# Tile 0's norms and its whole in-projection of the second mixer moved inside the last retrieval layer, with eight weight chunks loaded twice

## The chip, the cores and the metric

The kernel is one program on one core of a Trainium2 chip, float32 throughout. The metric is its time on the device in microseconds: 2351.18 us as the median of three runs (2349.12 to 2351.82). The work is done by TensorE (PE: matmuls and transposes, into the eight PSUM banks), VectorE (DVE), ScalarE (ACT), GpSimd (POOL, which here issues the gathers) and SyncE (SP, which issues the weight loads). 16 DMA engines carry both kinds of transfers.

## What is computed

256 tokens of width 1024 pass through two transformer blocks with a retrieval layer each, then through a third block with a hybrid mixer and a mixture of experts. The change touches the end of the second retrieval layer and the start of the hybrid mixer:

```python
def peer_ffn(h, w_q, sub_keys, down, up):      # retrieval; 8 heads, 16 picks each
    ...                                        # scores, top 16, idx and gate
    u = jnp.take(down, idx, axis=0)
    act = jax.nn.gelu(jnp.einsum('thkd,td->thk', u, xb))
    v = jnp.take(up, idx, axis=0)
    return jnp.einsum('thk,thkd->td', gate * act, v)

x = x + g2 * peer_ffn(h2, ...)                 # second block
x = rms_norm(x, final_g)
u = rms_norm_2(x, g_mix)                       # third block
z = u @ w_in                                   # 1024 x 4904, split into 15 parts
y_a = nsa_attention(...) @ w_proj_nsa          # compressed, selected, window
y_b = gla_attention(...) @ w_proj_gla
h = x + (sigmoid(m_a) * y_a + sigmoid(m_b) * y_b) @ w_out
h = h + hier_moe(rms_norm_2(h, g_ffn), ...)    # 32 experts
```

## The kernel before

The tokens lie in two **tiles** of 128, tile 0 and tile 1, one token a partition. A retrieval layer makes 128 picks a token, so 256 picks in all, tile 0's first; the rows "down" and "up" of an expert lie side by side in memory. A pick is one indirect DMA issued by GpSimd: 128 rows of 2048 floats (1 MB) into one of eight slots, four in `G_arena` (arena) and four in two slots of the weight ring lent to the gathers (ring). The picks are counted in **blocks** of 16 (`g` from 0 to 15; tile 1's are 8 to 15) and in **groups** of two (`j` from 0 to 127, eight a block). For each pick DVE multiplies the gathered down row with the token and sums (`down`, L1484), ACT applies gelu and gate and makes two diagonal matrices (`weigh`, L899 to L908), and PE multiplies these with the up rows, eight matmuls a group into banks 0 to 3 (L2359). With that the slot is free, and GpSimd issues the next gather into it.

Other work is written by hand between the groups: the queries of later heads, the selection steps, and in the second layer what tile 0 needs next: its experts are added to x (`add_experts(0)`, after block 9), the norms `nf1` (with `final_g`) and `nmix` (with `g_mix`) follow in blocks 11 to 15, and its transposes come in the last block. Everything is in program order on each engine; semaphores order the engines among themselves. The weights come through a ring of four slots of 2 MB (`stream` lists the loads and the semaphore that frees each slot). SP issues them in the order of the program, so a load whose slot is not free holds up the loads behind it.

The mixer's in-projection is z = u @ w_in, in ten **chunks** of up to 512 columns (chunk 9 has 296), two tiles each: z(c, t) is chunk c of tile t, eight matmuls over the 1024 inputs, into a bank that ACT then copies to `z` (`z_out`). Before the change SP waits for the layer's last gather, then loads chunk 1, chunk 0, chunk 2 and so on. PE runs z(1,0) and z(0,0) while DVE and ACT make the norms of tile 1, then tile 1's transposes and z(1,1), z(0,1). The other sixteen tiles of z stand one or two at a time among the steps of the compressed attention (L2430 to L2519), the selected and window attention (`scores2`, `turns2`, `values2`; L2471 to L2510) and the gated linear attention. There DVE turns the queries and keys (`rope2`, L1619 to L1624), makes the softmaxes (L1689 to L1736) and the decays, and ACT does exponentials and copies out of PSUM.

`z` lies over the start of the arena: tile 0's half where the modulation rows 0 to 4 are, tile 1's half over the gather slots and what lies behind.

Of the kernel before, what the change touches and what calls it, by code (L numbers as in the profile page):

```python
# [86 lines left out]
Z_TILES = [(1, 0), (0, 0), (1, 1), (0, 1)] + [(c, t) for c in Z_ORDER[2:] for t in range(NT)]  # L87
Z_BANK = (4, 5, 6, 7, 4, 5, 6, 7) + 8 * (6,) + (4, 5, 2, 3)


def z_tiles_to(c):

    return Z_TILES.index((c, NT - 1)) + 1

# [31 lines left out]
TOTALS = [{SHADOW + 1 + c: c for c in range(10)}, {SHADOW + 3: 10, SHADOW + 4: 11}]  # L126
# [105 lines left out]
def program(nc, a, out):  # L232

    ctx = ExitStack()
    with ctx:
# [108 lines left out]

        class Temps:
# [84 lines left out]
        stream("in2", [dealt("w_in_2", c) for c in Z_ORDER[0:2]], lambda i: ("pin2", i + 3))  # L430
        regain(1, 0)
        stream("in2_third", [dealt("w_in_2", c) for c in Z_ORDER[2:3]], lambda i: ("pin2", 2 * i + 6))
        stream("w1k", [dealt("cmp_w1_k_2", 0, 16)], lambda c: ("hid", 1))
        stream("w1v", [dealt("cmp_w1_v_2", 0, 16)], lambda c: ("hid", 1))
        stream("in2_fill", [dealt("w_in_2", c) for c in Z_ORDER[3:8]], lambda i: ("pin2", 2 * i + 8))
        stream("nsa", [dealt("w_proj_nsa_2", 0, 4)], lambda c: ("branch", 4))
        stream("in2_last", [dealt("w_in_2", c) for c in Z_ORDER[8:10]], lambda i: ("pin2", 2 * i + 18))
# [13 lines left out]
        def z_load(c):  # L451

            i = Z_ORDER.index(c)
            for tag, first in (("in2_last", 8), ("in2_fill", 3), ("in2_third", 2), ("in2", 0)):
                if i >= first:
                    return wat[tag] + i - first
# [122 lines left out]
        def _(sp):  # L579
# [128 lines left out]
        def _(act_):  # L708
# [125 lines left out]

            def peer(l):
# [31 lines left out]
                def row_gain_out(n):  # L867
                    if n == 0:
                        act_.wait_ge(S["idx_ready"], 18)
                    act_.wait_ge(S["row_gain"], 6 + n + 1)  # L870
                    act_.activation(gvec[:, 1 - n // 2, 512 * (n % 2):512 * (n % 2) + 512], bank[(4, 5, 6, 7)[n]][:, :],
                                    ACT.Copy).then_inc(S["row_gain_ev"], 1)
# [38 lines left out]
                for j in range(GROUPS):  # L911
# [17 lines left out]
                    if l and g == 13 and i in (2, 3, 4, 5):  # L929
                        row_gain_out(i - 2)  # L930
                    first = ("n1_1", "nf1")[l]
                    if (g, i) == (11, 0):
                        act_.wait_ge(S["x_peer"], NT * l + 1)
                        tile_sum(x, h, 0)
                    if (g, i) == (13, 0):
                        tile_root(first, 0)
                    if l and (g, i) == (14, 2):
                        act_.wait_ge(S["normed"], normed("nf1", 1))
                        tile_sum(x, h, 0)
                    if l and (g, i) == (15, 0):  # L940
# [15 lines left out]

            act_.wait_ge(S["x_peer"], 2 * NT)
# [7 lines left out]
            def z_out(*tiles):  # L965

                for n in tiles:
                    c, t = Z_TILES[n]
                    c0, width = ZC[c]
                    act_.wait_ge(S["pin2"], n + 1)  # L970
                    act_.activation(z[:, t, c0:c0 + width], bank[Z_BANK[n]][:, 0:width], ACT.Copy).then_inc(S["pin2_ev"], 1)

# [3 lines left out]
            z_out(0, 1, 2, 3)  # L976
            evac("tkc", [kdT[:, 2 * g:2 * g + 2, :] for g in range(2)],
                 [bank[g][:, :].rearrange("p (k t) -> p k t", k=2) for g in range(2)])
            z_out(4, 5)
            act_.wait_ge(S["cmp_v"], 1)  # L980
            act_.activation(H1, H1, ACT.Gelu_apprx_tanh).then_inc(S["h1_gelu"], 1)
            z_out(6)
# [4 lines left out]
            z_out(7)  # L987
# [9 lines left out]
            z_out(8)  # L997
# [37 lines left out]
            z_out(9)  # L1035
            turned2_out(0)
            z_out(10)
            turned2_out(1)
            exps2(2)
            z_out(11)  # L1040
            nsa_out(0)
            exps2(3)
            z_out(12)
            turned2_out(2)
            z_out(13)
            turned2_out(3)
            z_out(14)
            nsa_out(1)
            z_out(15)
# [20 lines left out]
            z_out(16, 17)  # L1070
# [5 lines left out]
            z_out(18, 19)  # L1076
# [57 lines left out]
        def _(v):  # L1134
# [280 lines left out]
            def peer(l):  # L1415
# [63 lines left out]
                def down(g):  # L1479
                    t, hh = g // 8, g % 8  # L1480
                    for k in range(HEAD):
# [6 lines left out]
                        if l and (g, k) == (BLOCKS - 1, 5):  # L1488
                            tile_gained("nmix", 0, h, gvec[:, 0])
# [62 lines left out]
                for g in range(BLOCKS):  # L1552
                    down(g)
                    if g == 9:
# [3 lines left out]
                    if l and g == 11:  # L1558
                        tile_mean("nf1", 0)
                    if l and g == 13:  # L1560
                        v.wait_ge(S["row_gain_ev"], 4)
                        tile_gained("nf1", 0, x, gvec[:, 1])
                    if l and g == 14:
                        tile_mean("nmix", 0)
# [17 lines left out]
            tile_gained("nf1", 1, x, gvec[:, 1])  # L1582
            tile_mean("nmix", 1)
            tile_gained("nmix", 1, h, gvec[:, 0])
# [426 lines left out]
        def _(pe):  # L2011
# [266 lines left out]

            def peer(l):
# [66 lines left out]
                for j in range(GROUPS):  # L2346
# [36 lines left out]
                    if l and (g, i) == (12, 5):  # L2383
# [22 lines left out]
            def z_tiles(*tiles):  # L2406

                for n in tiles:
                    c, t = Z_TILES[n]
                    i = z_load(c)  # L2410
                    if t == 0:
                        wait_weight(pe, i)
                    earlier = [m for m in range(n) if Z_BANK[m] == Z_BANK[n]]
                    if earlier:
                        pe.wait_ge(S["pin2_ev"], earlier[-1] + 1)
                    accumulate(bank[Z_BANK[n]][:, 0:ZC[c][1]], [(tile(hT[:, q], t), slot(i)[:, q]) for q in range(KT)]).then_inc(
                        S["pin2"], 1)

            pe.wait_ge(S["turned_ev"], turned("tmix", 2))
            pe.wait_ge(S["mod_ev"], 8 + 12)  # L2420
            z_tiles(0, 1)
# [3 lines left out]
            z_tiles(2, 3)  # L2425
# [6 lines left out]
            z_tiles(4, 5)  # L2432
# [8 lines left out]
            z_tiles(6)  # L2441
# [4 lines left out]
            pe.wait_ge(S["pin2_ev"], 6)  # L2446
# [13 lines left out]
            z_tiles(7)  # L2460
# [54 lines left out]
            z_tiles(8)  # L2515
# [6 lines left out]
            z_tiles(9)  # L2522
            pe.wait_ge(S["c_pt_ev"], NT)
            pe.wait_ge(S["pin2_ev"], 8)
            turns2(0)
            scores2(2)
            z_tiles(10)
# [3 lines left out]
            z_tiles(11)  # L2531
            values2(1)
            z_tiles(12)
            turns2(2)
            z_tiles(13)
            values2(2)
            turns2(3)
            z_tiles(14)
            values2(3)
            z_tiles(15)  # L2540
# [36 lines left out]
            pe.wait_ge(S["pin2_ev"], 16)  # L2577
# [3 lines left out]
            z_tiles(16, 17)  # L2581
# [14 lines left out]
            for i, n in enumerate(HALVES):  # L2596
                if i == 2:
                    pe.wait_ge(S["operands_ev"], operand("tkd", 2))
                if i == 4:
                    pe.wait_ge(S["pin2_ev"], 18)  # L2600
# [36 lines left out]
            z_tiles(18, 19)  # L2637
# [219 lines left out]
```

## Time and profile before

| what | value |
|---|---|
| runs | 2349.12, 2351.18, 2351.82 us |
| profiled execution, device time | 2351.76 us |
| its span, first to last instruction | 2350.0 us |
| PE busy / DVE / ACT / POOL | 77% / 49% / 27% / 25% |
| second retrieval layer's gathers | about 920 to 1574 us |
| mixer, last retrieval matmul to first expert matmul | 1581 to 1874 us |
| mixture of experts | 1874 us to the end |

The span is cut into stretches by the timeline: gathers are issued up to 1557 us, the last lands at 1574 us, and the experts' first matmul starts at 1873.5 us. The granted clock of TensorE is a share of 2.4 GHz (1.0) and takes that level or half of it; a row's number is the mean over its stretch. In the timelines a matmul in float32 is counted as two, so "x16" is one tile of z.

### The profile page before, as it was taken

How to read it: one execution, taken by the hardware profiler on the slowest of the kernel's cores; microseconds unless marked ns; L12 is line 12 of the kernel's file. 1: busy time of each engine (PE TensorE's matmuls, PEld its weight loads, DVE VectorE, ACT ScalarE, POOL GpSimd, SP SyncE). 2: the span in 40 equal slices, each digit the busy share in tenths (PEclk: the TensorE clock that was granted, in tenths of full speed). 3: DMA queues.
4: the chain of work that ended last, by engine and by line, in shares of the span. 5: the costliest groups of instructions: out<-in, count | busy, mean ns of one | idle time of the engine just before them, and what ended most of it. 6: DMA issues, size and time to landing. Idle time of an engine off the chain costs nothing.

```text
span 2350.0 us, 25585 instructions
## 1 busy us (share of the span) xinstructions
PE 1799.8 (77%) x9657; PEld 768.5 (33%) x9657; DVE 1162.3 (49%) x2865; ACT 645.8 (27%) x1813; POOL 589.4 (25%) x516
## 2 busy tenths in 40 slices
PE   7999776656555567776555555569989999999998
PEld 3455442111111125442111111114445544444443
DVE  2335766676767556766676767554534311111111
ACT  2242333332333322333332333332432210000001
POOL 0001444444444431354444444430000000000000
PEclk9999998677778889997887778779999999999999
DMA  9596999999999987999999999996313399999996
GB/s 392 224 425 266 408 420 420 419 420 418 417 407 420 410 345 316 412 420 420 420 420 420 416 417 421 416 387 256 117 57 144 152 410 427 427 428 426 428 427 263
DMA packets 98217, 861.19 MB, mean 366 GB/s; under 512 B 11406, under 2 KB 11534, under 8 KB 12844
## 3 DMA queue, kind: packets, MB, share of 16 engines
q0 software_dynamic: 73728, 536.90, 55.3%
q1 hardware_dynamic: 24364, 322.62, 33.0%
q8 instruction: 78, 1.28, 0.2%
q14 instruction: 47, 0.39, 0.0%
HBM read 858.44 MB, written 1.05 MB: 366 GB/s over the span
## 4 chain that ended last, share of the span: by engine, by line
PE 45%; DMA 36%; DVE 8%; ACT 5%; issue 3%; POOL 3%; SPq 0%; POOLq 0%; DVEq 0%; ACTq 0%
DMA arena<-in_experts,arena 28%; PE bank L2021 12%; PE bank L2711 9%; PE bank L2359 8%; DMA ring<-in_experts,arena 5%; PE bank L2757 5%; DVE arena L1484 3%; PE bank L2721 2%; POOL arena L701 2%; PE bank L2125 2%; ACT arena L908 2%; PE bank L2137 1%; DMA arena<-in_w_up 1%; PE bank L2654 1%; ACT arena L903 1%
## 5 line engine op out<-in xcount | busy, mean ns | idle before, releaser
L2359 PE MATMUL bank<-arena 64*64 64x512 f32 x2080 | 342.5, 788 | 258.7 <-ACT arena L908 258.5
L2359 PE MATMUL bank<-ring,arena 64*64 64x512 f32 x2016 | 335.8, 796 | 227.9 <-ACT arena L908 227.6
L701 POOL DMA_INDIRECT arena<-in_experts,arena x260 | 300.3, 1155 | 655.9 <-PE bank L2359 347.2
L1484 DVE SCALAR_TENSOR_TENSOR arena<-arena,h 128x1024 f32<-128x1024 f32 x260 | 320.3, 1232 | 225.6 <-DMA arena<-in_experts,arena 224.0
L1484 DVE SCALAR_TENSOR_TENSOR ring<-ring,h 128x1024 f32<-128x1024 f32 x252 | 310.0, 1230 | 210.1 <-DMA ring<-in_experts,arena 209.4
L701 POOL DMA_INDIRECT ring<-in_experts,arena x252 | 288.9, 1146 | 318.3 <-PE bank L2359 275.7
L899 ACT ACTIVATE arena<-arena 128x2 f32<-128x2 f32 x256 | 52.1, 203 | 851.8 <-DVE arena L1484 466.5
L2359 PEld LDWEIGHTS bank<-arena 64*64 64x64 f32 x2080 | 80.9, 161 | 485.9 <-ACT arena L908 373.2
L2359 PEld LDWEIGHTS bank<-ring,arena 64*64 64x64 f32 x2016 | 79.6, 164 | 465.2 <-ACT arena L908 359.7
L2711 PE MATMUL bank<-ring,arena 128*64 128x512 f32 x768 | 223.5, 593 | 1.7 <-ACT arena L1101 1.2
L908 ACT ACTIVATE arena<-const,arena 128x128 f32<-128x128 f32 x512 | 177.6, 394 | 8.4
L2021 PE MATMUL bank<-ring,hT 128*128 128x512 f32 (+2 forms) x416 | 172.7, 572 | 6.4 <-DVE arena L1755 4.8
L1980 DVE TENSOR_TENSOR arena<-arena,bank 128x512 f32<-128x512 f32 x16 | 11.0, 689 | 307.1 <-PE bank L2711 307.1
L2021 PEld LDWEIGHTS bank<-hT,ring 128*128 128x128 f32 x1024 | 121.3, 196 | 38.6 <-issue 38.6
L2021 PE MATMUL bank<-hT,ring 128*128 128x128 f32 x1024 | 129.5, 283 | 1.7 <-ACT hT L845 1.7
L903 ACT ACTIVATE arena<-arena 128x1 f32<-128x1 f32 x512 | 123.0, 287 | 8.4
L2757 PE MATMUL bank<-ring,arena 128*64 128x512 f32 x256 | 113.3, 595 | 9.1 <-DVE arena L1982 9.1
L2711 PEld LDWEIGHTS bank<-ring,arena 128*64 128x64 f32 x768 | 71.6, 137 | 145.9 <-issue 144.6
L2757 PE MATMUL bank<-arena 128*64 128x512 f32 x256 | 113.3, 596 | 0.0
L2711 PE MATMUL bank<-arena 128*64 128x512 f32 x256 | 112.8, 594 | 0.0
L2021 PEld LDWEIGHTS bank<-ring,hT 128*128 128x128 f32 x416 | 78.7, 193 | 94.3 <-issue 85.0
L1101 ACT ACTIVATE arena<-bank 128x512 f32<-128x512 f32 x32 | 17.4, 594 | 211.0 <-PE bank L2021 211.0
(430 smaller groups left out, 1829.6 us busy)
## 6 DMA issues: line engine op xcount, KB each, us to landing
ring<-in_w_gate SPq DMA_DIRECT2D x32, 2048.0 KB, 14.8
ring<-in_mod_w SPq DMA_DIRECT2D x20, 2048.0 KB, 11.5
arena<-in_w_up SPq DMA_DIRECT2D x16, 2048.0 KB, 20.9
arena<-in_w_down SPq DMA_DIRECT2D x16, 2048.0 KB, 15.9
ring<-in_w_up SPq DMA_DIRECT2D x16, 2048.0 KB, 16.3
ring<-in_w_down SPq DMA_DIRECT2D x16, 2048.0 KB, 11.5
ring<-in_w_in SPq DMA_DIRECT2D x9, 2048.0 KB, 7.3
ring<-in_peer_w_q SPq DMA_DIRECT2D x8, 2048.0 KB, 12.9
```

What stands on the lines that cost most here:

```text
L701: pool.indirect_dma_start(out=gslot(l, n), out_offset=None, in_=a["experts"], in_offset=bass.IndirectOffsetOnAxis(ap=idx_all[:, t, at:at + ...
L899: link(act_.activation(part, part, ACT.Gelu_apprx_tanh))
L903: ins = act_.activation(act[:, t, k:k + 1], act[:, t, k:k + 1], ACT.Copy, scale=gate[:, t, k:k + 1])
L908: ins = act_.activation(diag[:, PER * (j % 2) + k], ident, ACT.Copy, scale=act[:, t, at + k:at + k + 1])
L1484: ins = v.scalar_tensor_tensor(out=row, in0=row, scalar=1.0, in1=h[:, t], op0=ALU.mult, op1=ALU.mult, accum_out=act[:, t, HEAD * hh + k:HE ...
L2021: ins = pe.matmul(dst, lhsT, rhs, start=i == 0, stop=i == len(pairs) - 1)
L2125: ins = pe.matmul(bank[IN_BANK[k]][:, 0:n], tile(hT[:, q], k % 2), slot(i)[:, q], start=q == 0, stop=q == KT - 1)
L2137: ins = pe.matmul(bank[7][32 * j:32 * j + 32, :], cwin[:, 2 * j + k, 31 - r:63 - r], slot(i)[:, 2 * j + k], start=r == 0 and k == 0, stop= ...
L2359: ins = pe.matmul(bank[2 * t + r][out_rows, :], diag[own_rows, PER * (j % 2) + k, own_rows], row[own_rows, 512 * c:512 * c + 512], start=j ...
L2711: ins = pe.matmul(bank[2 + j][CAP * k:CAP * k + CAP, :], xs[:, q, CAP * k:CAP * k + CAP], w_k[3 * k + j][:, q], start=q == 0, stop=q == KT ...
L2721: ins = pe.matmul(bank[4 + 2 * t + c][:, :], selT[:, t], ysb[:, c], start=i == 0, stop=i == PAIRS - 1, skip_group_check=True)
L2757: ins = pe.matmul(bank[c][CAP * k:CAP * k + CAP, :], hsel[:, f, CAP * k:CAP * k + CAP], w_k[3 * k + 2][:, f, 512 * c:512 * c + 512], start ...
```

## The change

Tile 0's part of the mixer's in-projection, all ten chunks, is done by PE in the last retrieval layer, between the groups from j = 91 (block 11) to j = 127, a quarter of a tile (two matmuls) at a time: 40 parts over 37 groups. For that tile 0's experts are added and its two norms are made in blocks 8 to 11, and its transposes come at j = 90. SP loads chunks 2 to 9, 1 and 0 in this order during the layer, through the two ring slots that are not lent. Chunks 1 and 0 stay in their slots for tile 1. Chunks 2 to 9 are loaded a second time after the layer for tile 1, and the mixer's part of the program has only the ten tiles of tile 1, in the places of the pairs. The row gains of the two norms move from `gvec` to the place of tile 0's scores, since `gvec` still holds tile 1's. The order of the rest stays.

```diff
-Z_TILES = [(1, 0), (0, 0), (1, 1), (0, 1)] + [(c, t) for c in Z_ORDER[2:] for t in range(NT)]
-Z_BANK = (4, 5, 6, 7, 4, 5, 6, 7) + 8 * (6,) + (4, 5, 2, 3)
+Z_PRE = (2, 3, 4, 5, 6, 7, 8, 9, 1, 0)
+Z_KEPT = Z_PRE[-2:]
+Z_TILES = [(c, 0) for c in Z_PRE] + [(c, 1) for c in Z_KEPT]
+Z_TILES += [(c, t) for c in Z_ORDER[2:] for t in range(NT) if t or c not in Z_PRE]
...
+Z_PARTS = 4 * len(Z_PRE)
+Z_PART_AT = {}
+for _n in range(Z_PARTS):
+    Z_PART_AT.setdefault(91 + (127 - 91) * _n // (Z_PARTS - 1), []).append((_n // 4, _n % 4))
...
-TOTALS = [{SHADOW + 1 + c: c for c in range(10)}, {SHADOW + 3: 10, SHADOW + 4: 11}]
+TOTALS = [{SHADOW + 1 + c: c for c in range(10)}, {SHADOW + 1: 10, SHADOW + 2: 11}]
...
-        stream("in2", [dealt("w_in_2", c) for c in Z_ORDER[0:2]], lambda i: ("pin2", i + 3))
+        stream("in2_pre", [dealt("w_in_2", c) for c in Z_PRE], lambda i: ("pin2", z_tile_to(Z_PRE[i], int(Z_PRE[i] in Z_KEPT))))
...
             load_weights("wq1_last", 1)
+            load_weights("in2_pre", len(Z_PRE))
             wait_gathered(sp, 1, PICKS * NT - 1)
-            load_weights("in2", 2)
...
-                    if l and g == 13 and i in (2, 3, 4, 5):
-                        row_gain_out(i - 2)
+                    if l and g == 9 and i < 4:
+                        row_gain_out(i)
+                    if l and (g, i) == (9, 1):
+                        act_.wait_ge(S["x_peer"], NT + 1)
+                        tile_sum(x, h, 0)
...
-                    if l and (g, i) == (15, 7):
+                    if l and (g, i) == (11, 3):
                         tile_turned_out("tmix", 0)
+                    if l:
+                        for n, part in Z_PART_AT.get(j - 2, ()):
+                            if part == 3:
+                                z_out(Z_TILES[n])
...
-                        if l and (g, k) == (BLOCKS - 1, 5):
-                            tile_gained("nmix", 0, h, gvec[:, 0])
+                        if l and (g, k) == (8, 10):
+                            add_experts(0)
+                        if l and (g, k) == (9, 6):
+                            tile_mean("nf1", 0)
+                        if l and (g, k) == (9, 14):
+                            v.wait_ge(S["row_gain_ev"], 4)
+                            tile_gained("nf1", 0, x, row_gains[:, 1])
+                        if l and (g, k) == (10, 8):
+                            tile_mean("nmix", 0)
+                        if l and (g, k) == (11, 1):
+                            tile_gained("nmix", 0, h, row_gains[:, 0])
...
+            def z_part(n, part):
+                c, t = Z_TILES[n]
+                i = z_load(c, t)
+                if part == 0:
+                    wait_weight(pe, i)
+                    earlier = [m for m in range(n) if Z_BANK[m] == Z_BANK[n]]
+                    if earlier:
+                        pe.wait_ge(S["pin2_ev"], earlier[-1] + 1)
+                for q in (2 * part, 2 * part + 1):
+                    ins = pe.matmul(bank[Z_BANK[n]][:, 0:ZC[c][1]], tile(hT[:, q], t), slot(i)[:, q], start=q == 0, stop=q == KT - 1,
+                                    skip_group_check=True)
+                if part == 3:
+                    ins.then_inc(S["pin2"], 1)
...
-                    if l and (g, i) == (BLOCKS - 1, 6):
+                    if l and (g, i) == (11, 2):
                         pe.wait_ge(S["normed"], normed("nmix", 1))
                         tile_transposes(h, 0)
+                        pe.wait_ge(S["turned_ev"], turned("tmix", 2))
+                    if l:
+                        for n, part in Z_PART_AT.get(j, ()):
+                            z_part(n, part)
...
-            z_tiles(0, 1)
             pe.wait_ge(S["normed"], normed("nmix", 2))
             tile_transposes(h, 1)
             pe.wait_ge(S["turned_ev"], turned("tmix", 4))
-            z_tiles(2, 3)
+            z_tiles((1, 1), (0, 1))
...
-            z_tiles(4, 5)
+            z_tiles((2, 1))
...
-            z_tiles(6)
             pe.wait_ge(S["h1_gelu"], 1)
...
             scores2(0)
-            z_tiles(8)
             for t in range(NT):
                 pe.wait_ge(S["c_p"], NT)
```

PE at the end of the retrieval layer before: L2359 is the matmuls of a group, L2036 transposes, L2021 with `hT` tiles of z, L2430 the next step of the mixer.

```order
L2359 MATMUL bank<-ring,arena 64x512 [waits diag_made]
L2359 MATMUL bank<-ring,arena 64x512 x7
L2036 MATMUL bank<-const,h 128x128 [waits normed]
L2036 MATMUL bank<-const,h 128x128 x7
L2359 MATMUL bank<-arena 64x512 [waits diag_made]
L2359 MATMUL bank<-arena 64x512 x7
L2021 MATMUL bank<-ring,hT 128x512 [waits w_landed1,mod_ev,turned_ev]
L2021 MATMUL bank<-ring,hT 128x512 x7
L2021 MATMUL bank<-ring,hT 128x512 [waits w_landed0]
L2021 MATMUL bank<-ring,hT 128x512 x7
L2036 MATMUL bank<-const,h 128x128 [waits normed]
L2036 MATMUL bank<-const,h 128x128 x7
```

The same place after the change, where the group's matmuls are L2406, the transposes L2062 and the tiles of z L2315:

```order
L2406 MATMUL bank<-ring,arena 64x512 [waits diag_made]
L2406 MATMUL bank<-ring,arena 64x512 x7
L2315 MATMUL bank<-ring,hT 128x512 x2
L2406 MATMUL bank<-arena 64x512 [waits diag_made]
L2406 MATMUL bank<-arena 64x512 x7
L2315 MATMUL bank<-ring,hT 128x512 x2
L2062 MATMUL bank<-const,h 128x128 [waits normed]
L2062 MATMUL bank<-const,h 128x128 x7
L2315 MATMUL bank<-ring,hT 128x512 [waits w_landed1,turned_ev]
L2315 MATMUL bank<-ring,hT 128x512 x7
```

Two matmuls of z stand behind each group, and between the last group and tile 1's transposes there are two matmuls instead of two tiles.

PE in the mixer before, from the compressed attention's hidden layer (L2438) to the turned queries (L2450); L2444 turns the hidden layer and waits for ACT's gelu:

```order
L2438 MATMUL bank<-ring,arena 64x256 [waits w_landed1,w_landed2,windows]
L2438 MATMUL bank<-ring,arena 64x256 x31
L2021 MATMUL bank<-ring,hT 128x512 [waits pin2_ev,w_landed0]
L2021 MATMUL bank<-ring,hT 128x512 x7
L2444 MATMUL bank<-const,arena 128x128 [waits h1_gelu]
```

And after (L2473, L2478):

```order
L2473 MATMUL bank<-ring,arena 64x256 [waits w_landed1,w_landed2,windows]
L2473 MATMUL bank<-ring,arena 64x256 x31
L2478 MATMUL bank<-const,arena 128x128 [waits h1_gelu]
L2478 MATMUL bank<-const,arena 128x128
L2484 MATMUL bank<-const,arena 128x128 [waits rope2,pin2_ev]
```

The tile of z that stood between the hidden layer and its wait for the gelu is gone. In the same way z(4,0), z(5,0), z(6,0) and z(7,0) are gone from among the scores, turns and values of the attention.

SP's loads before, from the last queries' weights on:

```order
L590 DMA ring<-in_peer_w_q 128x4096 [waits pq] x3
L590 DMA ring<-in_w_in 128x4096 [waits pq,gathered1]
L590 DMA ring<-in_w_in 128x4096 [waits pq]
L590 DMA ring<-in_w_in 128x4096 [waits up_used]
L590 DMA ring<-in_cmp_w_k 128x4096 [waits up_used]
```

And after (the line is L607):

```order
L607 DMA ring<-in_peer_w_q 128x4096 [waits pq] x3
L607 DMA ring<-in_w_in 128x4096 [waits pq] x2
L607 DMA ring<-in_w_in 128x4096 [waits pin2] x5
L607 DMA ring<-in_w_in 128x2368 [waits pin2]
L607 DMA ring<-in_w_in 128x4096 [waits pin2] x2
L607 DMA ring<-in_w_in 128x4096 [waits up_used,gathered1]
L607 DMA ring<-in_cmp_w_k 128x4096 [waits up_used]
```

Ten loads now stand ahead of the wait for the last gather (`gathered1`), each behind the tile that frees its slot (`pin2`), and two fewer behind it.

## Rows read from the trace of the kernel before

**Rows 1.** The page's DMA share and rate in 40 slices of the span.

```profile
DMA  9596999999999987999999999996313399999996
GB/s 392 224 425 266 408 420 420 419 420 418 417 407 420 410 345 316 412 420 420 420 420 420 416 417 421 416 387 256 117 57 144 152 410 427 427 428 426 428 427 263
```

**Rows 2.** Busy time of the engines in stretches of the second layer and the mixer.

```profile
core 0: us, PE busy (x) PEld busy (x) DVE busy (x) ACT busy (x) POOL busy (x), PEclk, DMA share, GB/s
1000.00:1080.00 80.00, 64.04 (x492) 36.32 (x496) 54.54 (x131) 27.97 (x91) 40.74 (x34) 0.94 1.01 419
...
1480.00:1560.00 80.00, 47.60 (x260) 10.76 (x256) 42.65 (x70) 26.80 (x87) 37.42 (x32) 0.71 1.01 421
...
1597.10:1733.10 136.00, 133.39 (x490) 64.80 (x491) 48.80 (x126) 41.85 (x118) 0.00 (x0) 0.99 0.36 137
```

**Rows 3.** DMA in 1010:1560; queue, kind: packets, MB, share of 16 engines.

```profile
DMA packets 31626, 230.49 MB, mean 419 GB/s; under 512 B 3507, under 2 KB 3507, under 8 KB 3507
...
q0 software_dynamic: 31597, 230.13, 101.0%
```

**Rows 4.** DMA issues of the span: count, size, median us to landing.

```profile
ring<-in_w_in SPq DMA_DIRECT2D x9, 2048.0 KB, 7.3
...
arena<-in_mod_w SPq DMA_DIRECT2D x4, 2048.0 KB, 13.8
...
ring<-in_w_in SPq DMA_DIRECT2D x1, 1184.0 KB, 5.2
```

**Rows 5.** SP's waits in 1500:1875: total us, times, longest.

```profile
SPq L590 <- DMA arena<-in_experts,arena: 519.9, 1, 519.9
```

**Rows 6.** PE's timeline, 1577 to 1799: start, us, line, shapes [idle before <-releaser].

```profile
1577.02 3.64 PE L2359 MATMUL bank<-arena 64*64 64x512 f32 x16 [1.99 <-ACT arena L908]
...
1595.35 1.04 PE L2036 MATMUL bank<-const,h 128*128 128x128 f32 x8
1597.12 14.00 PE L2021 MATMUL bank<-ring,hT 128*128 128x512 f32 x32 [0.74 <-ACT hT L749]
...
1611.83 13.90 PE L2021 MATMUL bank<-ring,hT 128*128 128x512 f32 x32
...
1632.72 7.13 PE L2021 MATMUL bank<-ring,hT 128*128 128x512 f32 x16
...
1653.68 8.07 PE L2021 MATMUL bank<-ring,hT 128*128 128x512 f32 x16
...
1695.24 7.13 PE L2021 MATMUL bank<-ring,hT 128*128 128x512 f32 x16
...
1716.48 7.03 PE L2021 MATMUL bank<-ring,hT 128*128 128x512 f32 x16
...
1754.66 15.64 PE L2021 MATMUL bank<-ring,hT 128*128 128x512 f32 x32 [4.78 <-DVE arena L1755]
...
1791.01 8.14 PE L2021 MATMUL bank<-ring,hT 128*128 128x296 f32 x32
```

**Rows 7.** Timelines of DVE and ACT, the same stretch.

```profile
1589.97 1.28 DVE L1179 SCALAR_TENSOR_TENSOR h<-x,stat,gvec 128x1024 f32<-128x1024 f32 x1
...
1626.47 0.43 DVE L1619 TENSOR_TENSOR arena<-arena 128x256 f32<-128x256 f32 x1 [8.55 <-ACT arena L971]
...
1638.86 0.42 ACT L981 ACTIVATE arena<-arena 128x256 f32<-128x256 f32 x1 [11.19 <-DVE arena L1656]
...
1658.04 0.43 DVE L1708 TENSOR_TENSOR arena<-arena,const 128x256 f32<-128x256 f32 x1
...
1699.29 0.49 ACT L1009 ACTIVATE h<-h,arena 128x256 f32<-128x256 f32 x1
...
1702.91 1.08 ACT L1020 ACTIVATE arena<-bank 128x512 f32<-128x512 f32 x2
...
1716.19 1.09 ACT L1020 ACTIVATE arena<-bank 128x512 f32<-128x512 f32 x2 [0.32 <-PE bank L2489]
...
1797.65 1.22 DVE L1853 TENSOR_TENSOR arena<-arena 128x1024 f32<-128x1024 f32 x1
```

More of the change, by code:

```diff
@@ L449, in row_load, with z_load @@
             return wat["rows"] + r if r < 15 else wat["row_last"]
-        def z_load(c):
+        def z_load(c, t):
+            if c in Z_KEPT or (t == 0 and c in Z_PRE):
+                return wat["in2_pre"] + Z_PRE.index(c)
             i = Z_ORDER.index(c)
-            for tag, first in (("in2_last", 8), ("in2_fill", 3), ("in2_third", 2), ("in2", 0)):
+            for tag, first in (("in2_last", 8), ("in2_fill", 3), ("in2_third", 2)):
                 if i >= first:
@@ L833, in _, with z_out @@
             transposes_out("tcat")
+            def z_out(*tiles):
+                for c, t in tiles:
+                    n = Z_TILES.index((c, t))
+                    c0, width = ZC[c]
+                    act_.wait_ge(S["pin2"], n + 1)
+                    act_.activation(z[:, t, c0:c0 + width], bank[Z_BANK[n]][:, 0:width], ACT.Copy).then_inc(S["pin2_ev"], 1)
             def peer(l):
@@ L928, in peer @@
                         mod_total_out(TOTALS[l][g])
[L929 to L937 removed]
+                    if l == 0 and (g, i) == (11, 0):
+                        act_.wait_ge(S["x_peer"], 1)
+                        tile_sum(x, h, 0)
+                    if l == 0 and (g, i) == (13, 0):
+                        tile_root("n1_1", 0)
+                    if l and g == 9 and i < 4:
[3 more added lines that the diff above has]
+                        tile_sum(x, h, 0)
+                    if l and (g, i) == (9, 5):
+                        tile_root("nf1", 0)
+                    if l and (g, i) == (10, 2):
                         act_.wait_ge(S["normed"], normed("nf1", 1))
                         tile_sum(x, h, 0)
[L940 removed]
+                    if l and (g, i) == (10, 6):
                         tile_root("nmix", 0)
[L942 removed]
+                    if l and (g, i) == (11, 3):
                         tile_turned_out("tmix", 0)
+                    if l:
+                        for n, part in Z_PART_AT.get(j - 2, ()):
+                            if part == 3:
+                                z_out(Z_TILES[n])
                 root_table()
@@ L955, in _ @@
             peer(1)
+            for j in (GROUPS, GROUPS + 1):
+                for n, part in Z_PART_AT.get(j - 2, ()):
+                    if part == 3:
+                        z_out(Z_TILES[n])
             act_.wait_ge(S["x_peer"], 2 * NT)
@@ L963, in _ @@
             tile_turned_out("tmix", 1)
[L965 to L971, printed above, removed]
             act_.wait_ge(S["angles"], 1)
@@ L1553, in peer @@
                     down(g)
-                    if g == 9:
+                    if l == 0 and g == 9:
                         add_experts(0)
@@ L2277, in pool_bands, with z_tiles @@
                         ins.then_inc(S["operands"], 1)
+            def z_part(n, part):
[9 more added lines that the diff above has]
+                                    skip_group_check=True)
+                if part == 3:
+                    ins.then_inc(S["pin2"], 1)
+            def z_tiles(*tiles):
+                for c, t in tiles:
+                    for part in range(4):
+                        z_part(Z_TILES.index((c, t)), part)
             def peer(l):
@@ L2382, in peer @@
                             row_gain(n, n - 4)
-                    if l and (g, i) == (12, 5):
+                    if l and (g, i) == (8, 3):
                         pe.wait_ge(S["mod_ev"], 8 + 12)
@@ L2404, in _ @@
             peer(1)
[L2406 to L2420, printed above, removed]
-            z_tiles(0, 1)
             pe.wait_ge(S["normed"], normed("nmix", 2))
@@ L2459, in _ @@
             ins.then_inc(S["operands"], 1)
-            z_tiles(7)
+            z_tiles((3, 1))
             pe.wait_ge(S["cmp_v"], 2)
@@ L2580, in _ @@
             pe.wait_ge(S["ya"], 2)
-            z_tiles(16, 17)
+            z_tiles((8, 1))
             pe.wait_ge(S["gla_v"], 4)
```

72 lines of the change are left out of this document (31 added, 41 removed).

## The prediction

> **What bounds the kernel now.** I read the page's rate of the DMA engines over the span first. From the start of the second layer's gathers to their end it stands at 412 to 421 GB/s with a share of 9, the highest digit, and falls to 57 to 152 in the mixer [rows 1]. So the change moves bytes into the one stretch that has no room, and takes matmuls out of one with room on the DMA side. The windows say the same by stage: in 1480:1560 the DMA share is 1.01 while PE is busy 47.60 us of 80, DVE 42.65 and ACT 26.80; 32 gathers pass in 80 us, 2.5 us each. In the mixer, 1597 to 1733, PE is busy 133.39 of 136 us and the DMA share is 0.36 [rows 2]. The queue table shows that the gathers alone take 101.0% of the engines' time, and carry 230 MB in 550 us, 419 GB/s [rows 3]. SP has nothing to do there: it waits 519.9 us in one piece for the last gather [rows 5], so the loads can start as soon as the program lets them. Then I read the timelines of PE, DVE and ACT through the mixer side by side, to see for each tile of z what would be late if the tile were not there [rows 6, 7].
>
> **The retrieval layer: ten loads added.** Nine of 2048 KB and one of 1184 KB [rows 4], 19,616 KB or 20.09 MB. At 419 GB/s [rows 3] that is 47.9 us, and all of it on the path: no load can start before the engines are full, and whichever of the queues goes first, the last gather lands when all the bytes have. Does a second queue add rate? While the query weights were loaded beside gathers, 1000:1080, the rate was 419 as well [rows 2]. The bounds: if the engines' small dips fill up (the best slice shows 421 in this stretch, the mean of 1010 to 1560 is 419 [rows 1, 3]) and part of the drain at the end too, 44 us; if the mixture costs a little more than either kind alone, 51 us. I take 47.9.
>
> The Trainium skill, "DMA: Bandwidth & Descriptors", section "Where 436 GB/s comes from", says that for transfers between HBM and SBUF the HBM side binds, at about 358 GB/s a core. By that the loads would cost 56.1 us (an estimate from this page) and the sum below would be some 8 us higher. The trace does not agree: 419 GB/s over 550 us, and the measurement decides. What is left of such a loss is the second rival below.
>
> **What is added beside it.** PE gets 80 matmuls. Two matmuls are a quarter of a tile's 7 us [rows 6], 1.8 us a group at the full clock. A group lasted 5.0 us and will last about 6.1 (74 gathers of 2.5 us, and eight loads of 5.0 us, over 37 groups). PE is busy 47.60/16 = 3.0 us a group [rows 2]; with the quarter, at the granted clock of 0.71, 5.5 us. It fits, and a busier PE had a higher clock: in 1000:1080 it was busy 64.04 of 80 us at 0.94, with the DMA share still at 1.01 [rows 2]. So I cost it at nothing, covered by the transfers. Without this cover it is a rival below. The waits on weights: a load beside other traffic lands in about 13.8 us [rows 4], and its slot is free a tile ahead, about 22 us. ACT's ten copies of tiles come into the layer, and the norms and `add_experts(0)` into earlier blocks of it, on engines with half or more of their time free [rows 2]. The last quarter, behind the last group, delays nobody: DVE's sum waits for the group alone.
>
> **The mixer: what the ten tiles taken out buy.** 67 us of matmuls go (nine of about 7, one of 4). I follow what ends last at each place; gains add up.
>
> 1. *Tile 1's norms.* z(1,0) and z(0,0) lay beside them. DVE ends the norm at 1589.97 + 1.28 = 1591.25 [rows 7], PE turned at 1595.35, and z(1,1) started 1.77 us later at 1597.12 [rows 6]. Now PE turns at 1591.25: 4.1 us, for 14 us of matmuls.
> 2. *z(2,0)*, first of the two at 1611.83, 6.95 us [rows 6]. DVE's rotation waits for the copy of z(2,1) [rows 7], so all 6.95 count: 11.0.
> 3. *z(3,0)*, 7.13 us at 1632.72. The rotation starts at 1626.47, and ACT's gelu behind it ends at 1638.86 + 0.42 = 1639.28 [rows 7], 0.4 us before PE was there. With both 11.0 earlier DVE's chain is late next: 0.4 us, together 11.4, and PE waits some 6 us.
> 4. *z(4,0)*, 8.07 us to 1661.75 [rows 6]. PE next needs DVE's probabilities, ready at 1658.04 + 0.43 [rows 7]: 3.3 us, 14.7.
> 5. *z(5,0)*, about 7.1 like its neighbours; I find nothing late behind it: 21.8.
> 6. *z(6,0)*, 7.13 us at 1695.24. ACT's exponentials end at 1699.8, and its copy of the turned weights began at 1702.91 [rows 7]. It now begins at 1699.8: 3.1, 24.9.
> 7. *z(7,0)*, to 1716.48 + 7.03 = 1723.5. The values wait for ACT's copy, done at 1717.28 [rows 6, 7]: 6.2, 31.1.
> 8. *z(8,0)*, one of the two at 1754.66; the next steps of DVE are done well ahead: 6.95, 38.1.
> 9. *z(9,0)*, half of 8.14 at 1791.01. DVE's normed output is ready at 1798.87, when PE ends: 0.1, 38.2.
>
> So 38.2 us, about 29 of the 67 being turned into waits of PE on DVE and ACT.
>
> **PE's clock in the new waits.** After its one long wait in the mixer, 4.78 us, PE's next pair of tiles took 15.64 us, against 13.90 for another pair: 1.7 us lost [rows 6]. Points 1, 3, 4 and 6 leave four new waits of 3 to 9 us. Each costs between nothing (the small steps behind it wait for DVE or ACT anyway) and 1.7. I take 1.0 each, 4 us, with 0 to 7 as bounds. The Trainium skill has the same rule, in "TensorE: Matmul & The Clock Gate", section "HAM oscillation — how this bites in real kernels": bursts of matmuls with waits between them come back at the lower clock each time. The row agrees with it, and it speaks against a change that thins out a dense stretch.
>
> **The sum.** The profiled execution took 2351.76 us (span 2350.0). +47.9 - 38.2 + 4.0 = +13.7, so 2365.5. The median of the runs is 0.6 us below the profiled execution: 2364.9. What follows the mixer starts from the same steps as before and keeps its length.
>
> **The rivals.**
>
> - *PE sets the pace of the layer.* At the half clock a group's matmuls take 3.64 us [rows 6], and a quarter of a tile twice 1.77, 3.5: 7.2 us against the 6.1 of the transfers. At a clock of 0.71, 58% of the time is at the half, so 37 x 0.58 x 1.1 = 24 us more: 2389. For it: PE's clock is low where it has waits. Against it: 1000:1080, where more work beside the gathers raised the clock. 7 in 100.
> - *Loads and gathers together run slower than gathers alone.* The lowest rate of a full slice is 407 [rows 1]. At that rate the 225 us of these 37 groups take 3% more, 7 us: 2372. Against it: 419 in 1000:1080 [rows 2]. 4 in 100.
> - *The two halves balance.* If the layer costs its lower bound of 44 us and no wait costs clock, the change is +5.8 us. A few microseconds more in the mixer, for instance if DVE's chains of points 3 and 4 start earlier than I put them, give no change, 2351. 12 in 100.
> - *The mixer gives all that is taken out: faster.* If nothing of DVE and ACT were late behind the tiles, all that stood on PE's path would count: 4.1 us of point 1 and 54 of the other eight tiles, 58 us; 47.9 - 58 = -10, 2341. It decides from the point where the mixer gains more than 47.9, that is where the waits of points 3, 4, 6 and 9 together take under 10 us instead of 20. For it: in the mixer PE is busy 98% [rows 2]. Against it: the rows of DVE and ACT that end just ahead of PE [rows 7]. 8 in 100.
>
> My forecast has the remaining 69. The price of each outcome is known to some 3 us on the layer and 4 on the mixer, so the forecast's own range is 2357 to 2373. The range for 8 in 10 goes on towards no change on the one side and a slower layer on the other: 2353 to 2377. A difference of 0.2%, 4.7 us, is about what a measurement of this kernel can tell from none. Slower by more: 80 in 100; within: 12; faster: 8.
>
> **What would show it.** In the profile after, the last gather lands about 48 us later, at 1622, with the DMA share at 1.01 and some 420 GB/s up to there. If the share sinks below 1 in the blocks with tiles of z, PE or the slots pace the layer. From the last group's matmuls to the first of the experts there should be about 259 us instead of 293, and PE should wait before the turned hidden layer (on ACT's gelu, some 6 us), before the compressed attention's turns (on DVE) and before the turned weights of the third softmax (on ACT). If it waits at none of these, the mixer gains more than I say; if DVE starts its rotation no earlier, less. The forecast is wrong as a whole if the layer does not get longer by about the loads' bytes.

## The result, and the profile after

The changed kernel took 2370.71 us (median of 4 runs, 2368.08 to 2373.55), the kernel before 2350.72 us in its runs beside it. The ratio is 1.0086, with a 95% interval from 1.0071 to 1.0101: slower by about 20 us, by more than the 0.2% that can be told from no change. The time lies inside the range, on the side that had 80 in 100, and 5.8 us above the forecast of 2364.9. One of e2's six executions below, 3162.46 us at a granted clock of 0.577, was a slow one, and e2's median leaves it out. The profiled execution took 2370.12 us (span 2368.3), 18.4 more than before.

Two stretches explain it. The layer, from its first gather to its last matmul, grew from 660.8 us (919.85 to 1580.66) to 707.2 (918.68 to 1625.88): +46.4. From there to the experts' first matmul it went from 292.88 us to 265.91: -27.0. The layer began 1.2 us earlier, and from the experts to the end it is 476.5 us in both. 46.4 - 27.0 - 1.2 = 18.2. The last gather landed where it was forecast to (1622): DVE starts the last sum at 1621.17 us, 1574.26 before.

The page's rate over the span, after:

```profile
DMA  9596999999999987999999999996522499999996
GB/s 389 231 423 262 412 419 420 420 420 420 409 417 418 419 350 304 421 420 421 420 417 420 405 419 423 421 422 264 209 92 116 178 384 427 428 427 427 427 427 264
```

One slice of the layer that stood at 387 [rows 1] is now 422; the rest stands where it stood. The extra bytes did not raise the rate, they made the stretch longer. The DMA queues in 1010:1600 (packets, MB, share of the 16 engines) and two lines of SP's waits in 1000:1700 (total us, times, longest):

```profile
DMA packets 32594, 247.12 MB, mean 419 GB/s; under 512 B 3618, under 2 KB 3618, under 8 KB 3618
...
q0 software_dynamic: 31124, 226.65, 92.7%
q1 hardware_dynamic: 1440, 20.09, 8.0%
```

```profile
SPq L607 <- PE bank L2315: 551.0, 12, 338.3
...
SPq L606 <- PE bank L2406: 40.8, 1, 40.8
```

The mean is 419 as before [rows 3]. The loads' queue carried 20.09 MB beside the gathers, and the engines are full at 100.7%. Where SP waited for the last gather [rows 5], it now waits for the tiles that free its slots; it is the loads' pace that PE sets, not the layer's.

The windows (columns as in [rows 2]): a stretch of the layer, and the whole mixer. First after, then the mixer before.

```profile
1480.00:1560.00 80.00, 57.41 (x244) 17.35 (x243) 36.67 (x64) 22.14 (x71) 25.35 (x25) 0.83 1.01 421
...
1625.88:1891.79 265.91, 222.65 (x878) 120.78 (x878) 127.33 (x345) 82.00 (x177) 0.00 (x0) 0.89 0.41 161
```

```profile
1580.66:1873.54 292.88, 276.47 (x1034) 144.60 (x1033) 127.31 (x345) 85.76 (x186) 0.00 (x0) 0.97 0.39 154
```

In the layer the DMA share stays at 1.01 and PE's clock went up, from 0.71 to 0.83, under the added tiles. The mixer's rows hold the account. Some 67 us of matmuls left it (the ten tiles took 69.3 us there before, and 2.0 us of the last quarter still stand in it), but PE's busy time fell only by 276.47 - 222.65 = 53.8, so what stayed takes some 13.2 us longer, at a clock of 0.89 instead of 0.97. And PE's idle time rose from 16.4 us to 43.3, by 26.9. 67 - 13.2 - 26.9 = 26.9, the gain. That the longer matmuls are the clock's doing is tested in e5.

PE's timeline after, as in [rows 6] (L2062 and L2671 turn tiles, L2315 is a tile of z, L2478 turns the hidden layer, L2523 the weights of the attention, L2552 the compressed attention's weights):

```profile
1636.53 1.97 PE L2062 MATMUL bank<-const,h 128*128 128x128 f32 x8 [8.73 <-DVE h L1203]
1639.18 15.45 PE L2315 MATMUL bank<-ring,hT 128*128 128x512 f32 x32 [0.69 <-ACT hT L766]
...
1675.97 0.69 PE L2478 MATMUL bank<-const,arena 128*128 128x128 f32 x2 [6.54 <-ACT arena L1010]
...
1696.52 1.91 PE L2552 MATMUL bank<-const,arena 128*64 128x128 f32 x8 [4.53 <-DVE arena L1734]
...
1730.13 1.32 PE L2523 MATMUL bank<-const,arena 128*128 128x128 f32 x8 [4.17 <-ACT arena L1047]
1731.24 8.55 PE L2315 MATMUL bank<-ring,hT 128*128 128x512 f32 x16
...
1776.71 9.79 PE L2315 MATMUL bank<-ring,hT 128*128 128x512 f32 x16 [4.79 <-DVE arena L1781]
...
1815.97 1.77 PE L2671 MATMUL bank<-const,arena 128*128 128x128 f32 x8 [3.77 <-DVE arena L1879]
1818.52 12.78 PE L2047 MATMUL bank<-ring,arena 128*128 128x512 f32 x24 [0.78 <-ACT arena L735]
```

Six waits, each followed by a slow piece. Tile 1's transposes take 1.97 instead of 1.04 us and its two tiles 15.45 instead of 14.00; z(6,1) takes 8.55 and z(8,1) 9.79 where a tile took 7.0 to 7.1 [rows 6]; the last projection takes 12.78 instead of 10.54:

```profile
1800.86 10.54 PE L2021 MATMUL bank<-ring,arena 128*128 128x512 f32 x24 [0.83 <-ACT arena L718]
```

The granted clock right behind four of the six waits is near the lower of its two levels, 0.5 (columns as in [rows 2]):

```profile
1636.53:1641.50 4.97, 4.28 (x11) 2.74 (x12) 4.21 (x14) 2.93 (x5) 0.00 (x0) 0.50 0.46 185
1675.97:1679.30 3.33, 3.33 (x18) 2.92 (x18) 0.00 (x0) 1.58 (x3) 0.00 (x0) 0.50 1.03 443
1776.71:1782.50 5.79, 5.79 (x8) 2.43 (x9) 5.79 (x21) 0.00 (x0) 0.00 (x0) 0.54 0.00 0
1815.97:1824.00 8.03, 7.25 (x16) 3.82 (x17) 0.00 (x0) 5.97 (x7) 0.00 (x0) 0.57 1.00 400
```

### The profile page after: what moved, and what is told of

Read it like the earlier page. It is cut to its first block and busy times, and to the rows that moved or that the text cites. A ratio compares the mean times of both kernels' runs of the same rounds, so it can differ in the third digit from the quotient of the medians.

```text
span 2368.3 us, 25603 instructions
## 1 busy us (share of the span) xinstructions
PE 1810.5 (76%) x9657; PEld 774.6 (33%) x9657; DVE 1161.7 (49%) x2865; ACT 647.6 (27%) x1814; POOL 578.5 (24%) x516
## 5 line engine op out<-in xcount | busy, mean ns | idle before, releaser
L2406 PE MATMUL bank<-arena 64*64 64x512 f32 x2080 | 340.5, 783 | 243.6 <-ACT arena L933 241.2
L2406 PE MATMUL bank<-ring,arena 64*64 64x512 f32 x2016 | 325.3, 773 | 224.7 <-ACT arena L933 224.5
L718 POOL DMA_INDIRECT ring<-in_experts,arena x252 | 276.6, 1098 | 346.7 <-PE bank L2406 303.3
L2406 PEld LDWEIGHTS bank<-arena 64*64 64x64 f32 x2080 | 81.0, 160 | 464.6 <-ACT arena L933 346.5
L2406 PEld LDWEIGHTS bank<-ring,arena 64*64 64x64 f32 x2016 | 77.8, 161 | 446.7 <-ACT arena L933 344.1
L2315 PE MATMUL bank<-ring,hT 128*128 128x512 f32 (+1 forms) x320 | 154.5, 626 | 5.5 <-DVE arena L1781 4.8
L2315 PEld LDWEIGHTS bank<-ring,hT 128*128 128x128 f32 x320 | 61.9, 206 | 101.6 <-issue 93.7
L1125 ACT ACTIVATE arena<-bank 128x512 f32<-128x512 f32 x32 | 17.4, 595 | 210.1 <-PE bank L2047 210.1
```

The costliest lines, as they stand in the source:

```text
L718: pool.indirect_dma_start(out=gslot(l, n), out_offset=None, in_=a["experts"], in_offset=bass.IndirectOffsetOnAxis(ap=idx_all[:, t, at:at + ...
L2315: ins = pe.matmul(bank[Z_BANK[n]][:, 0:ZC[c][1]], tile(hT[:, q], t), slot(i)[:, q], start=q == 0, stop=q == KT - 1, skip_group_check=True)
L2406: ins = pe.matmul(bank[2 * t + r][out_rows, :], diag[own_rows, PER * (j % 2) + k, own_rows], row[own_rows, 512 * c:512 * c + 512], start=j ...
```

## The experiments

Theory: the bytes alone lengthen the layer, the list of points 1 to 9 is right, and what the mixer lacks against it (38.2 - 27.0 = 11 us) is PE's clock behind the waits. Rivals: PE's tiles or the order of the loads lengthen the layer; DVE's or ACT's chains came earlier by less than the list says. Lengths of the layer and the mixer are from one profiled execution of each kernel; the layer differs by some 2 us between kernels with the same loads. e1 to e4 ran on one chip and e5 to e9 on another, each beside the kernel before, so across the two the ratios are compared.

**Norms alone (e1).** Tile 0's experts, norms and transposes early as in the change, no tile and no load moved:

```diff
-Z_PRE = (2, 3, 4, 5, 6, 7, 8, 9, 1, 0)
+Z_PRE = ()
```

> Tile 0's norms, transposes and row gains lie where the change puts them (blocks 8 to 11), but no tile of z and no load is moved. Theory (the layer is paced by its transfers, the moved steps lie beside them): 2351, within 2 us of the kernel before, the layer's length as before. Rival (the moved steps hold up the slots in the blocks where DVE is busier): the layer 3 to 6 us longer, 2354 to 2357.

2352.52 us, ratio 1.0002 (0.9993 to 1.0011). The layer took 658.3 us, the mixer 296.6. Norms inside the layer are free there. This kernel is the base for the next ones, which share its order. Its mixer is 3.7 us longer than before and its layer 2.5 us shorter, so the two together hardly move:

```profile
1583.43 15.70 PE L2324 MATMUL bank<-ring,hT 128*128 128x512 f32 x32 [2.73 <-DMA ring<-in_w_in]
```

PE has nothing to do while chunk 1's weights land, and the tiles behind that wait are slow too (15.70 against 13.97).

**Loads alone (e2).** As e1, with the ten loads put in at groups 91 to 123. Nobody reads them:

```diff
+            for i in range(10):
+                sp.wait_ge(S["up_used"], GROUPS + 91 + 36 * i // 10)
+                load_weight(wat["spare"] + i)
```

> As e1_norms_only, with ten loads of the same chunks and sizes issued in blocks 11 to 15 into the two ring slots that are not lent; nobody reads them, and the in-projection stays in the mixer as before. Theory (the layer grows by the loads' bytes, whoever uses them): 20.09 MB at 419 GB/s, +47.9, 2398 to 2400, the mixer unchanged at 293 us. Rival (a part of the layer's growth comes from PE's two matmuls behind each group): clearly less, about +30, 2380.

2399.38 us, ratio 1.0210 (1.0197 to 1.0224). The layer took 706.8 us, 48.5 more than in e1, with no tile of z in it. A stretch of it (columns as in [rows 2]):

```profile
1480.00:1560.00 80.00, 39.38 (x204) 8.69 (x200) 31.97 (x57) 19.19 (x67) 27.66 (x26) 0.69 1.01 422
```

The bytes make the whole growth: 20.09 MB in 48.5 us is 414 GB/s, and the time lies in the 2398 to 2400 expected. That PE's tiles lengthen the layer falls, and so does the order of the loads, which here wait for no tile.

**Four chunks that the list calls good (e3), and four that it calls poor (e4).** Only these chunks early; 1 and 0 are loaded behind the layer, as before the change:

```diff
-Z_PRE = (2, 3, 4, 5, 6, 7, 8, 9, 1, 0)
-Z_KEPT = Z_PRE[-2:]
+Z_PRE = (2, 5, 7, 8)        # e4: (3, 4, 6, 9)
+Z_KEPT = ()
```

> Only chunks 2, 5, 7 and 8 of tile 0 are done inside the layer (16 quarters over j = 91 to 127); the other six tiles of tile 0 stay in the mixer, and chunks 1 and 0 are loaded once, after the layer. Theory (a chunk costs its bytes in the layer, 5.0 us, and buys what stood on PE's path in the mixer): layer +20.0; mixer -6.95 -7.1 -6.2 -6.95 = -27.2, and up to 2 us back for the clock; together -5 to -7, 2344 to 2346. Rival (PE's clock takes back as large a share of any gain as in the change, some 11 of 38): -27.2 + 8 + 20 = +1, 2352.

> The same with chunks 3, 4, 6 and 9. Theory: layer 7.5 MB, +17.9; mixer -0.4 -3.3 -3.1 -0.1 = -6.9, and 3 to 4 us back for the clock; together +14, 2363 to 2366. Rival (what a chunk buys is its matmul time): 7 + 7 + 7 + 4 = 25 us off the mixer, together -7, 2344.

e3: 2343.15 us, ratio 0.9963 (0.9950 to 0.9975), faster than both kernels. e4: 2371.61 us, ratio 1.0092 (1.0077 to 1.0106). The layers are alike, 679.0 and 678.3 us. The mixers are 268.65 and 296.67, against 296.58 in e1: -27.9 for the four that the list puts at 27.2, and nothing for the four that it puts at 6.9. e3 came out a microsecond under the 2344 to 2346 expected, e4 six over its 2363 to 2366. The mixers of e1 and e4, then PE in e4's:

```profile
1580.70:1877.28 296.58, 278.32 (x1033) 144.93 (x1033) 127.22 (x345) 85.76 (x186) 0.00 (x0) 0.96 0.39 154
...
1596.67:1893.34 296.67, 261.02 (x974) 137.55 (x974) 127.22 (x345) 84.84 (x183) 0.00 (x0) 0.93 0.39 152
...
1656.68 0.69 PE L2491 MATMUL bank<-const,arena 128*128 128x128 f32 x2 [6.52 <-ACT arena L1014]
...
1678.12 1.91 PE L2566 MATMUL bank<-const,arena 128*64 128x128 f32 x8 [5.47 <-DVE arena L1743]
...
1719.20 1.11 PE L2536 MATMUL bank<-const,arena 128*128 128x128 f32 x8 [4.17 <-ACT arena L1053]
1720.15 8.73 PE L2324 MATMUL bank<-ring,hT 128*128 128x512 f32 x16
...
1815.93 1.97 PE L2688 MATMUL bank<-const,arena 128*128 128x128 f32 x8 [3.77 <-DVE arena L1888]
1818.67 12.50 PE L2056 MATMUL bank<-ring,arena 128*128 128x512 f32 x24 [0.78 <-ACT arena L737]
```

These four chunks are those whose tiles filled waits. Taking them out puts waits in, and the slow pieces behind them (again 8.73 and 12.50) cost the 6.9 that was left: of some 25 us of matmuls moved, PE's idle time takes back 17.4 (18 by the list), and what stayed runs some 8 us longer, at a clock of 0.93. The expectation had put that at 3 to 4. In e3 none of the four waits is there.

**The change with its waits filled (e5).** Matmuls that nobody reads stand in six places of PE's program where it waits, into banks that are free there:

```diff
             z_tiles((1, 0), (0, 0))
+            keep_warm(9, 0)
             pe.wait_ge(S["normed"], normed("nmix", 2))
...
+            keep_warm(7, 1)
             pe.wait_ge(S["h1_gelu"], 1)
```

> The change as it is, with matmuls that nobody reads put where PE waits in the mixer: 9 before tile 1's transposes, 7 before the turned hidden layer, 4 before the compressed attention's turns, 4 between the second and third turn of the third softmax, 5 before z(8,1), 4 before the turned output. Theory (the 11 us that the mixer gained less than the list of what ends last are PE's lower clock after its new waits): the waits stay, the clock comes back, the mixer 256 to 259 instead of 266 us, 2361 to 2364. Rival (the 11 us are something else, such as later loads or slower copies): the mixer stays at 265 or longer, 2370 or more.

2357.03 us, ratio 1.0020 (1.0011 to 1.0030), against 1.0086 for the change. Its layer is as long, 707.2 us; its mixer is 255.35 us instead of 265.91, where 256 to 259 was expected. By the ratios e5 is some 15 us under the change (2361 to 2364 us was expected): 10.6 of them are the mixer's in the profiles, 1.9 lie ahead of the layer, and the rest is not accounted for. PE at the same places as above (L2572 turns the compressed attention's weights), the mixer's window, and the granted clock at five of the places:

```profile
1634.64 1.09 PE L2071 MATMUL bank<-const,h 128*128 128x128 f32 x8 [1.01 <-DVE h L1212]
1636.47 14.00 PE L2324 MATMUL bank<-ring,hT 128*128 128x512 f32 x32 [0.74 <-ACT hT L768]
...
1690.66 1.06 PE L2572 MATMUL bank<-const,arena 128*64 128x128 f32 x8 [1.84 <-DVE arena L1743]
1691.66 1.83 PE L2520 MATMUL bank<-arena 64*128 64x256 f32 x8
1693.42 8.08 PE L2324 MATMUL bank<-ring,hT 128*128 128x512 f32 x16
...
1725.14 7.03 PE L2324 MATMUL bank<-ring,hT 128*128 128x512 f32 x16
...
1769.08 7.13 PE L2324 MATMUL bank<-ring,hT 128*128 128x512 f32 x16 [0.50 <-DVE arena L1790]
...
1806.67 10.54 PE L2056 MATMUL bank<-ring,arena 128*128 128x512 f32 x24 [0.83 <-ACT arena L737]
```

```profile
1623.99:1879.34 255.35, 239.60 (x945) 126.73 (x944) 127.13 (x345) 81.33 (x177) 0.00 (x0) 0.97 0.43 168
```

```profile
1634.64:1641.50 6.86, 6.12 (x20) 3.24 (x21) 4.57 (x14) 2.82 (x5) 0.00 (x0) 1.00 0.33 136
1671.79:1674.00 2.21, 2.21 (x21) 1.97 (x22) 0.22 (x2) 1.47 (x3) 0.00 (x0) 1.00 1.01 430
1690.66:1695.00 4.34, 4.34 (x18) 2.63 (x19) 4.24 (x11) 2.65 (x11) 0.00 (x0) 0.65 0.00 0
...
1769.08:1776.00 6.92, 6.92 (x16) 3.10 (x17) 6.85 (x23) 0.00 (x0) 0.00 (x0) 1.00 0.01 2
1804.75:1812.00 7.25, 6.42 (x21) 3.34 (x22) 1.38 (x2) 5.86 (x7) 0.00 (x0) 1.00 1.00 398
```

At all places but one the pieces are back at the length of the fast ones and at the full clock, and the mixer is at 0.97. At the compressed attention's weights 1.84 us of wait are left, the clock is 0.65, and 1.83 and 8.08 us follow, where 1.13 and 7.13 are the fast lengths, a loss of some 1.7 us that stays in e5. No work was taken away, and DVE and ACT have the same steps in the same order; PE's filled waits and its clock are what differs. That DVE's or ACT's chains are late by more than the list says falls with it.

**The four good chunks earlier (e6), with one wait filled (e7).** Quarters from group 91 to 121 instead of 127, so that PE's last one does not stand behind the last group; e7 also has five unread matmuls ahead of the tile of chunk 8:

```diff
-    Z_PART_AT.setdefault(91 + (127 - 91) * _n // (Z_PARTS - 1), []).append((_n // 4, _n % 4))
+    Z_PART_AT.setdefault(91 + (121 - 91) * _n // (Z_PARTS - 1), []).append((_n // 4, _n % 4))
...
+            keep_warm(5, 0)
             pe.wait_ge(S["ya"], 2)
```

> As e3_four_good, with the 16 quarters over j = 91 to 121 instead of 127, so that no tile of z stands behind the last groups. Theory (a quarter behind the last group is off the path): as e3_four_good, 2343, within 2 us. Rival (PE's work in the last groups delays the end of the layer): 2 to 3 us less, 2340 to 2341.

> As e6_four_early, with 5 matmuls that nobody reads in PE's one long wait of the mixer, before z(8,1). Theory (the clock that is lost after this wait comes back): the tile behind it 7.1 us instead of 10.2, 2 to 3 us less than e6_four_early, 2340 to 2341. Rival (the steps behind that tile wait for DVE anyway): the same as e6_four_early.

2347.33 us (ratio 0.9979, 0.9970 to 0.9988) and 2344.29 (0.9962, 0.9949 to 0.9976). Earlier quarters are no gain: 2343 within 2 us was expected, and the rival's 2340 to 2341 is missed as well. The first tiles of the mixer in e3, then in e6, show what they gave away:

```profile
1600.18 14.00 PE L2324 MATMUL bank<-ring,hT 128*128 128x512 f32 x32 [0.78 <-DMA ring<-in_w_in]
```

```profile
1597.78 15.70 PE L2324 MATMUL bank<-ring,hT 128*128 128x512 f32 x32 [2.32 <-DMA ring<-in_w_in]
```

In e3 the last quarter ran while chunk 1's weights landed, and the tiles behind it were fast; in e6 PE waits there, and its mixer is no shorter without the quarter (269.0 us against 268.65). Why e6's median is 4 us above e3's stays open: the intervals of the ratios overlap, and e6's profiled execution (2342.80) is its fastest. In e7 the tile of chunk 8 takes 7.13 us, and e7 is 3.0 us below e6, as the theory says, but the intervals overlap and the 2340 to 2341 expected is missed.

**One wait filled, with four chunks early (e8) and with none (e9).** The same five unread matmuls, in e3 and in e1:

```diff
+            keep_warm(5, 0)
             pe.wait_ge(S["ya"], 2)
```

> Chunks 2, 5, 7 and 8 early, as in e3, with five matmuls that nobody reads in PE's wait ahead of the two halves of chunk 8. In e3 that wait was 4.78 us and the tile behind it took 10.21 us instead of 7.03. Theory (the wait's price is the clock it leaves behind): the tile takes 7.1 us again and the time is 2 to 4 us below e3's 2343, so 2339 to 2341. Rival (the price is paid elsewhere, so that filling one wait only moves the slow piece): the tile gets faster and the time stays at 2343.

> No tile and no load moved (as in e1, 2352.5), with the same five matmuls that nobody reads ahead of z(8,0), where the kernel before has its one long wait of 4.78 us in the mixer and its pair of tiles took 15.64 us against 13.90. Theory: 1.7 to 3 us less than e1, 2349.5 to 2351, so that what e8 gains beyond this is owed to the four chunks alone. Rival (unread matmuls gain something whatever waits there are): more than 4 us less, under 2348.

e8: 2343.36 us (0.9964, 0.9952 to 0.9976), e3's time again, although its tile fell from 10.21 to 7.13 us:

```profile
1596.91 9.94 PE L2324 MATMUL bank<-ring,hT 128*128 128x512 f32 x20
1607.35 7.13 PE L2324 MATMUL bank<-ring,hT 128*128 128x512 f32 x16 [0.50 <-DMA ring<-in_w_in]
...
1751.94 7.13 PE L2324 MATMUL bank<-ring,hT 128*128 128x512 f32 x16 [0.50 <-DVE arena L1790]
```

Its mixer is 3.7 us shorter than e3's in the two profiles, but the median is not lower: the theory's 2339 to 2341 is missed, and the rival's outcome, a faster tile and the same time, is what was measured. Where the gain went is not shown. The runs of one kernel scatter by 3 to 5 us to either side, and here the first tiles of the mixer came out slow at first (9.94 us for the last quarter's four matmuls and sixteen of z(1,0)). e9: 2348.99 us (0.9990, 0.9981 to 0.9999), 3.5 below e1, half a microsecond below the theory's window of 2349.5 to 2351; its pair of tiles takes 14.00 us instead of 15.70. By the ratios it gains 2.8 us, known to some 3, so the rival's 4 us and more is less likely but not excluded. So some 3 us could be had by unread matmuls alone, against the 8 to 9 us that e3 gains without any. The best versions are e3 and e8, some 8 us under the kernel before and 27 under the change.

## Why the prediction was right, and where its sum was off

*The layer*: +46.4 us against +47.9. Right in kind and size: full engines, the same 419 GB/s, and e2 shows that bytes alone do it. (One reading of [rows 1] is off and nothing hangs on it: the mixer's first slice, at 256 GB/s, was left out of the "57 to 152".)

*PE's quarters cost nothing*: right. The clock rose in the layer as the row of 1000:1080 suggested [rows 2], and e2 without them is no shorter.

*The list of gains*: right. Measured from the end of the layer to the same step of PE, what each kernel is earlier than before:

| up to | list | after | e5 |
|---|---|---|---|
| z(1,1), point 1 | 4.1 | 3.2 | 4.0 |
| hidden layer, point 2 | 11.0 | 8.6 | 10.9 |
| its turn, point 3 | 11.4 | 8.9 | 11.2 |
| compressed weights' turn, point 4 | 14.7 | 10.3 | 14.3 |
| third softmax's weights, point 6 | 24.9 | 18.7 | 22.8 |
| z(7,1), point 7 | 31.1 | 23.2 | 28.9 |
| step behind z(8,1), point 8 | 38.1 | 29.0 | 37.4 |
| gated attention's turn, point 9 | 38.2 | 28.2 | 37.6 |
| first expert matmul | 34.2 | 27.0 | 37.5 |

The last entry of the list has the clock term in it. With the waits filled, the list comes out to within 0.7 us at the end. Two errors of that column nearly cancel: 1.6 of e5's gain at point 8 is a loss that the kernel before had already behind its old wait (15.64 against 14.00 [rows 6]), and 1.7 us of clock are still lost in e5 at the compressed weights, which is most of what it lacks at points 6 and 7. Every wait named in advance is there: 6.54 us for the gelu against "some 6", and the waits for DVE and for ACT before the turns; the 26.9 us of new idle time answer to the 29.

*The clock in the new waits*: the term that was mis-sized, 4 us with 0 to 7 as bounds, where e5 gave back 10.6, or 9 without the loss that was there before. Two things were wrong in it. It counted four waits and there are six: the wait ahead of z(8,1) was old, but the one tile behind it now loses 2.7 us where the pair had lost 1.6 (why it is more is not shown); and point 9, "0.1 us", leaves a wait of 3.77 ahead of the last projection, which the prediction's own faster rival counts among its waits and the clock term does not. And the price of 1.7, taken from a pair of big tiles [rows 6], was called an upper bound: the small steps behind a wait were said to wait for DVE or ACT anyway, but around tile 1's transposes, the gelu's turn and z(8,1) the column "after" falls behind "e5" by 2.3, 1.7 and 2.7 us. At the compressed weights the two columns lose alike, so this pair of kernels does not show that price. Nor could one row be a bound: behind the same wait of 4.78 us a tile of z took 10.21 us in e3 and 8.65 in e6.

*The total*: in part luck. The mixer came out at 265.9 us where about 259 was forecast, 7.2 us too little and beyond the 4 us that were allowed on it, with the clock term past its upper bound of 7. The layer, 1.5 us shorter and begun 1.2 us earlier than in the sum, hid 2.7 of them.

*The rivals*: PE setting the pace falls by e2; a slower mixture falls by the 419 GB/s; the balance and the faster case needed a mixer that gives over 38, which even e5 does not. The faster case was near in one way: with the right four chunks the change is faster, e3.

## What to carry to other kernels

Moving matmuls into a stretch that transfers bind pays only for those that nothing else covers where they stood: price each by what would be late without it, and against the time of its bytes (here 5.0 us a load, which chunks 2, 5, 7 and 8 together repay and 3, 4, 6 and 9 do not). A tile that fills a wait also holds the clock, so count every wait of some microseconds that it leaves, old ones beside it too, at about 2 us (1.5 to 3.1 here). To see whether such a list is right, fill the waits with matmuls that nobody reads.

## What was not expected of the hardware

The clock's price per wait was up to 2.7 us in the change, and it did not grow with the wait: 2.3 us behind 8.73 and 2.7 behind 4.79. It was not the same behind the same wait either: behind 4.78 us it was 3.1 in e3 (10.21 against 7.13), 1.5 in e6 (first and second line below) and 1.6 in the kernel before. And PE's clock in the layer depends on what fills it, 0.69 in e2, 0.71 before and 0.83 after in stretches with the DMA share at 1.01, while the change's layer is as long as e2's (707.2 and 706.8 us).

```profile
1751.64 10.21 PE L2324 MATMUL bank<-ring,hT 128*128 128x512 f32 x16 [4.78 <-DVE arena L1790]
1752.58 8.65 PE L2324 MATMUL bank<-ring,hT 128*128 128x512 f32 x16 [4.78 <-DVE arena L1790]
```
